# Expert weight pieces issued by two engines in turn instead of one

**Profiler page.** How to read it: one execution, slowest core, us unless ns; L and a number is a source line. 1 busy time by engine, 2 the same in 40 slices (tenths; PEclk the granted TensorE clock), 3 DMA queues, 4 the chain that set the end, 5 groups by cost and what they waited for, 6 DMA issues and landing times.

```text
span 1260.3 us, 16346 instructions
## 1 busy us (share of the span) xinstructions
PE 1195.4 (95%) x7265; PEld 576.0 (46%) x7265; DVE 292.0 (23%) x639; ACT 188.3 (15%) x359; POOL 12.7 (1%) x27
## 2 busy tenths in 40 slices
PE   5999999999999999999999999999898989998986
PEld 4788668876533433434333333334242433333322
DVE  1155473343321111121111111122111111111111
ACT  2363212323210010000010000000000000100002
POOL 1000000100000000000000000000000000000000
PEclk9999999999999999999999999999999999999999
DMA  9451668337999999999999999999999999999994
GB/s 234 113 148 37 216 188 202 102 102 293 408 430 426 427 426 430 426 428 427 429 427 426 429 426 428 426 429 426 428 428 427 428 426 429 427 426 430 426 428 196
DMA packets 82973, 447.80 MB, mean 355 GB/s; under 512 B 13866, under 2 KB 52912, under 8 KB 58192
## 3 DMA queue, kind: packets, MB, share of 16 engines
q1 hardware_dynamic: 72672, 440.19, 85.7%
q0 software_dynamic: 1520, 4.36, 1.1%
q10 hardware_dynamic: 8704, 2.12, 0.8%
HBM read 444.56 MB, written 2.10 MB: 354 GB/s over the span
## 4 chain that ended last, share of the span: by engine, by line
PE 61%; DMA 35%; DVE 2%; ACTq 1%; issue 0%; ACT 0%; SPq 0%; DVEq 0%
DMA ring<-w_gate_up 24%; PE ps L1555 21%; DMA ring<-w_down 10%; PE ps L1575 8%; PE ps L1170 8%; PE ps L1258 4%; PE ps L1542 3%; PE ps L1602 3%; PE ps L1446 2%; PE ps L1245 2%; PE ps L1564 2%; PE ps L1593 1%; ACTq L641 1%; PE ps L1198 1%; PE ps L1585 1%; DMA consts<-cst 1%
## 5 line engine op out<-in xcount | busy, mean ns | idle before, releaser
L1555 PE MATMUL ps<-ring,xT 128*64 128x512 f32 x2048 | 462.5, 597 | 24.4 <-DMA ring<-w_gate_up 23.0
L1555 PEld LDWEIGHTS ps<-ring,xT 128*64 128x64 f32 x2048 | 140.8, 137 | 314.6 <-issue 288.0
L1575 PE MATMUL ps<-ring,aT 128*64 128x512 f32 x1024 | 229.4, 597 | 16.3 <-DMA ring<-w_down 16.3
L1575 PEld LDWEIGHTS ps<-ring,aT 128*64 128x64 f32 x1024 | 73.8, 138 | 168.1 <-issue 147.2
L1120 DVE TENSOR_SCALAR gc<-ps 128x512 f32<-128x512 f32 x32 | 22.1, 691 | 402.1 <-PE ps L1555 402.1
L1170 PE MATMUL ps<-hT,wbuf 128*128 128x256 f32 (+1 forms) x432 | 98.6, 386 | 2.8 <-DVE hT L769 2.8
L1075 DVE TENSOR_TENSOR xT<-ps,vec 128x512 f32<-128x512 f32 x32 | 22.1, 691 | 338.3 <-PE ps L1542 338.3
L1170 PEld LDWEIGHTS ps<-hT,wbuf 128*128 128x128 f32 (+1 forms) x432 | 81.2, 190 | 18.1 <-issue 3.1
L1258 PE MATMUL ps<-hT,wbuf 128*128 128x256 f32 x384 | 85.9, 382 | 0.4 <-ACT mb L602 0.4
L1258 PEld LDWEIGHTS ps<-hT,wbuf 128*128 128x128 f32 x384 | 72.1, 190 | 12.1 <-issue 2.6
L732 ACT ACTIVATE sgm<-gc 128x512 f32<-128x512 f32 x32 | 20.2, 630 | 368.9 <-DVE gc L1120 368.9
(11 more groups left out here) (256 smaller groups left out, 660.9 us busy)
## 6 DMA issues: line engine op xcount, KB each, us to landing
ring<-w_gate_up SPq DMA_DIRECT2D x128, 2048.0 KB, 41.1
ring<-w_down SPq DMA_DIRECT2D x63, 2048.0 KB, 40.9
wbuf<-w_in SPq DMA_DIRECT2D x26, 512.0 KB, 4.2
wbuf<-w_in SPq DMA_DIRECT2D x12, 1024.0 KB, 6.6
wbuf<-w_in SPq DMA_DIRECT2D x2, 2048.0 KB, 9.7
wbuf<-w_out SPq DMA_DIRECT2D x8, 512.0 KB, 4.3
ring<-w_down SPq DMA_DIRECT2D x2, 1024.0 KB, 41.0
xacc<-x SPq DMA_DIRECT2D x2, 512.0 KB, 3.6
```

The costliest lines, as they stand in the source:

```text
L1555: last = mm(bank(GU_BANK + q, 0, 512, slice(64 * half, 64 * half + 64)), x_, w[:, r0 + D * half + 512 * q:r0 + D * half + 512 * (q + 1)], ...
L1575: last = mm(bank(DN_BANK, 0, 512, slice(64 * half, 64 * half + 64)), aT[:, c0:c0 + SLOTS], w[:, D * r + 512 * half:D * r + 512 * (half + 1 ...
```

**Starting point.**

| | before |
|---|---|
| time, median of 3 runs | 1262.27 us |
| time of the profiled execution | 1262.21 us |
| its span in the profile | 1260.3 us |
| TensorE (PE) busy | 1195.4 us, 95% |
| VectorE (DVE) busy | 292.0 us, 23% |
| ScalarE (ACT) busy | 188.3 us, 15% |
| moved by DMA | 447.80 MB, mean 355 GB/s |
| chain that ended last, by engine | PE 61%, DMA 35%, DVE 2%, ACTq 1% |
| granted TensorE clock, mean | 0.995 of full |

**Task.**

```python
h = rms_norm(x); z = h @ w_in                    # combined projection
x = x + (g_a * rwkv7(z) + g_b * gmlp(z)) @ w_out  # both mixers, gated merge
h = rms_norm(x)                                  # 256 tokens
top_v, top_i = top_k(h @ w_router + b_router, 4) # 4 of 32 experts
gates = softmax(top_v)
# for each expert e, over the tokens that chose it:
hgu  = h[tok] @ w_gate_up[e] + b_gate_up[e]      # 1024 x 2048
gate = minimum(hgu[:, 0::2], 7); up = clip(hgu[:, 1::2], -7, 7)
act  = gate * sigmoid(1.702 * gate) * (up + 1)
y    = act @ w_down[e] + b_down[e]               # 1024 x 1024
x = x + sum over the chosen experts of gates * y
y = rms_norm(x)
```

**Modification.** The first ten pieces (the first fill of the ring) are still issued by SyncE. Of the others SyncE issues those with an even number, and ScalarE, on its own DMA queue, those with an odd number. ScalarE waits for the same `pieces_read` count as SyncE would, at three places of its program for an expert: after the copy of `ysl` for the last down piece of expert e - 2 (one odd piece), and before the sigmoid of expert e for its gate-up pieces (two odd pieces); in a further pass, also at its start. The lists of pieces and the issuing function move ahead of the engines' programs.

```diff
+        def weights_into(eng, n):
+            lo = 2 * D * (n == PIECES - 1)
+            eng.dma_start(ring[slot_of(n)][:, lo:lo + pieces[n].shape[-1]], pieces[n]).then_inc(ring_full[slot_of(n)], 16)
+
+        def refilled(p, n):
+            before = n - RING if n >= RING else n + RING * (FILLS[n] - 1) - PIECES
+            return p * PIECES + before + 1
...
             def weights(p, read_count=None):
                 for n in range(RING if read_count is not None else 0, PIECES):
                     if read_count is not None and n == PIECES // 2:
                         read_count()
-                    before = n - RING if n >= RING else n + RING * (FILLS[n] - 1) - PIECES
-                    sp.wait_ge(sm["pieces_read"], p * PIECES + before + 1)
-                    load(n)
+                    if n % 2 == 0:
+                        sp.wait_ge(sm["pieces_read"], refilled(p, n))
+                        weights_into(sp, n)
...
+            def odd_weights(p, ns):
+                for n in ns:
+                    if n % 2 and n < PIECES:
+                        act.wait_ge(sm["pieces_read"], refilled(p, n))
+                        weights_into(act, n)
+
             def moe(p, read_count=None):
                 if read_count is None:
                     last_slots_out(p - 1)
+                    odd_weights(p, range(RING))
                 for e in range(EXPERTS + 1):
+                    freed = gu_piece(e, 0) + RING
                     if e >= 2:
                         n = dn_pieces(e - 2)[-1][0]
                         act.wait_ge(sm["pieces_read"], p * PIECES + n + 1)
                         act_(ysl[:, :], bank(DN_BANK), ACT.Copy).then_inc(sm["ysl_out"], 1)
+                        odd_weights(p, range(freed - 2, freed))
...
+                    odd_weights(p, range(freed, freed + 4))
                     if e < EXPERTS:
                         act.wait_ge(sm["gc_ready"], after(p, e + 1))
                         act_(sgm[:, :], gc[:, :], ACT.Sigmoid, scale=ALPHA).then_inc(sm["sig_done"], 1)
```

More of the change, by code:

```diff
@@ L353, in fill_of @@
             return p * FILLS[n % RING] + (n // RING + 1)
+        gu_v = w_gate_up[0].rearrange("e (k p two) n -> e k p (two n)", p=P, two=2)
+        dn_v = w_down[0].rearrange("e (j p four) n -> e j p (four n)", p=P, four=4)
+        pieces = [gu_v[0, k, :, :] for k in range(KT // 2)]
+        for e in range(1, EXPERTS):
+            pieces += [gu_v[e, k, :, :] for k in range(KT // 2)]
+            pieces += [dn_v[e - 1, j, :, :] for j in range(2)]
+        pieces += [dn_v[EXPERTS - 1, 0, :, :], dn_v[EXPERTS - 1, 1, :, 0:2 * D], dn_v[EXPERTS - 1, 1, :, 2 * D:4 * D]]
+        assert len(pieces) == PIECES and RING % 2 == 0
+        def weights_into(eng, n):
[4 more added lines that the diff above has]
+            return p * PIECES + before + 1
         def more_passes(eng, one_pass):
@@ L406, in _ @@
                 sp.dma_start(unit((k + 4) % 8), w_out[0, k * P:(k + 1) * P, :]).then_inc(unit_sem("o", k), 16)
[L408 to L420, removed]
             for n in range(3):
                 sp.wait_ge(sm["y_done"], n + 2)
-                load(n)
-            load(3)
-            load(4)
+                weights_into(sp, n)
+            weights_into(sp, 3)
+            weights_into(sp, 4)
             sp.wait_ge(sm["m_ready"], KT * NCH)
-            load(5)
-            load(6)
+            weights_into(sp, 5)
+            weights_into(sp, 6)
             sp.wait_ge(sm["out_done"], 2 * TB)
             for n in range(7, RING):
-                load(n)
+                weights_into(sp, n)
             def weights(p, read_count=None):
```

**After the run.** About level: a run takes 0.23% more time than it did.

| | before | after |
|---|---|---|
| time, median of 20 runs each | 1262.62 us | 1265.38 us |
| lowest to highest | 1261.18 to 1264.03 us | 1264.43 to 1267.07 us |
| ratio after to before, 95% interval | | 1.0023 (1.0016 to 1.003) |
| span of the profiled execution | 1260.3 us | 1263.9 us |
| TensorE (PE) busy | 1195.4 us | 1205.0 us |

What follows compares the result with a forecast made beforehand. The prediction took the DMA transfers to bound the kernel where the change acts. It added 1 us for the end to 1262.3 us, giving 1263.3 us, between 1257 and 1270 us.

Steps and rivals of the forecast that it cites:

- A second queue adds no rate: From about 347 us on, the 16 DMA engines are always busy at 426 to 430 GB/s; a second queue only shares them.
- ScalarE's issues cost nothing: ScalarE's added 0.33 us for each of about 90 pieces falls into gaps of 5 to 13 us, off the path.
- When pieces land matters at the end alone: Neighbouring pieces travel side by side, the earlier landing up to 4.9 us later; the ring absorbs this except at the end.
- the tail: At the last two experts' down projections, 7.0 us each, paired landing leaves more work: 0 to 3.5 us, likeliest 1 us.
- One reading: Where the change acts, TensorE is busy in 185 to 191 of each 200 us, otherwise mostly waiting for pieces.

**Why the prediction was near, and which term was too small.**

**A second queue adds no rate: right.** The prediction said that the 16 DMA engines had no free time to give. After the change they still moved 427 or 428 GB/s, and with two queues up to piece 144 of the 193 and one from there on the kernel took 1262.1 us, the time of before. The Trainium skill (DMA: Bandwidth & Descriptors, section "Issuing engines are not separate DMA queues") says that transfers end on the same 16 engines whichever engine starts them and interleave there; the trace agrees: the second queue's share of the engines' time rose from 0.8% to 36.2% and the rate stayed.

**ScalarE's issues cost nothing: right.** That same run let ScalarE issue 67 pieces and was no slower.

**When pieces land matters at the end alone: right in mechanism, too small in size.** The prediction said that two neighbouring pieces now travel side by side, that the earlier of a pair lands up to 4.9 us later, and that the ring absorbs this until the end. The trace shows it: the even pieces 12 to 188 land 5.5 or 5.6 us later than before, 1.1 us of which the profiled execution lost in its start-up, ahead of the change, and the order of the pieces stays. For the tail the prediction put 0 to 3.5 us, 1 us as the likeliest; 2.8 us were measured, and 1265.4 us lies inside the range of 1257 to 1270 us. This is the main cause of the outcome: the odd pieces on the second queue share the engines' rate with even ones that TensorE needs sooner. At the end of the kernel piece 184, the first of the last expert, lands 5.5 us later in the profiled execution (4.4 us without the start-up), while the last piece of all lands at 1247.4 us instead of 1245.6, and of these 1.8 us the start-up has 1.1. Such a delay suffices without a second queue: with SyncE alone and just piece 184 issued behind 185, the kernel took 3.9 us more, and behind 186, 8.6 us more.

**The step that failed** was the place of the tail. The prediction looked at the down projections of the last two experts, 17 us of chain, and at the last byte. The piece that decides, 184, lands 47 us before the end. That the 2.8 us still fall within 0 to 3.5 us is in part luck, since that range was made for other pieces. An expert's six pieces take 29.4 us, and TensorE's work on it about 25.4 us (in the kernel before from 1192.5 to 1221.8 us, less 4.0 us of waits); what it loses at the last expert it can make up only out of the later waits there, and these were 2.65 us. The windows from the landing of piece 184 on show it as bytes, before, then after, then with the odd pieces on ScalarE's queue from piece 145 on only, which took 1273.4 us (first column the window, then its length, last column GB/s):

```profile
1211.00:1246.00 35.00, 31.51 (x148) 10.89 (x150) 3.04 (x4) 4.56 (x8) 0.00 (x0) 1.00 0.86 362
```
```profile
1217.00:1248.00 31.00, 30.50 (x138) 10.83 (x140) 3.05 (x4) 3.08 (x6) 0.00 (x0) 0.95 0.81 342
```
```profile
1222.40:1250.00 27.60, 27.05 (x132) 9.86 (x132) 3.04 (x4) 3.08 (x6) 0.00 (x0) 1.00 0.64 270
```

Time times rate gives 12.7, 10.6 and 7.5 MB still to come: bytes that TensorE did not yet need had gone ahead, one piece's worth (2.1 MB) in the change and two and a half where the second queue opened late and 11 us were lost. The bytes of the whole kernel are the same; what differs is how many of them moved ahead of the piece that TensorE waits for. The end of the transfers does not tell: where 11 us were lost, the last piece landed at 1244.6 us, 1 us earlier than before.

**A cost that the prediction did not have** is the clock after a longer wait. In the profiled execution of the change TensorE waits 2.7 us for piece 184, and the window from 1215 to 1220 us, which holds the end of this wait and the work after it, has a granted clock of 0.69; the first 24 matmuls behind the wait take 7.03 us. With the odd pieces on ScalarE's queue from piece 145 on only they took 5.37 us after a wait just as long, at a full clock. Before the end a lower clock costs nothing. The windows of 200 us show it, before and then after (PEclk is the third number from the end):

```profile
1000.00:1200.00 200.00, 184.86 (x906) 68.31 (x904) 28.55 (x57) 14.82 (x27) 0.00 (x0) 1.00 1.01 428
```
```profile
1000.00:1200.00 200.00, 190.26 (x921) 71.31 (x922) 31.82 (x61) 15.45 (x28) 0.00 (x0) 0.97 1.01 428
```

The granted clock is 0.97 instead of 1.00, the rate the same, and the even pieces keep their lag of 5.5 us. Over the whole execution the same 7265 matmuls were busy 9.6 us longer, at a mean clock of 0.985 instead of 0.995, and the time grew by less. Behind the last wait the clock adds 1.7 us in this execution. Over the runs the time does not follow the mean clock: five of the twenty runs of the change had a mean clock of 0.998 or 0.999 and took 1265.1 to 1266.8 us, four had 0.985 and took 1265.3 to 1266.3 us. How the 2.8 us of the median divide between the late piece and the clock stays open.

**One reading was too wide.** The prediction has TensorE busy in 185 to 191 of each 200 us where the change acts. That holds from 600 us on; from 400 to 600 us the windows of the kernel before show it busy all the time, with the transfers at the same 427 and 428 GB/s. No term of the sum rests on it.

**What to carry to other kernels.**

Where the transfers already run at full rate, a second issuing queue moves no more bytes and changes only when each piece lands, and a ring with one consumer wants its pieces whole, one after another, in the order of use. Look then at the last wait that the chain shows, count the consumer's work behind it, and ask of a change whether the piece of that wait comes earlier or later; the share of busy time will not tell. If two queues are wanted for another reason, going back to one queue for the last 48 of 193 pieces was free here (1262.1 against 1262.15 us).

**What the runs showed of the hardware.**

Opening a second queue beside a full one lets the newcomer overtake. With ScalarE's queue used from piece 145 on only, piece 145 landed 13.8 us after its issue, and piece 144, issued 4.8 us earlier on the full queue, 64.7 us after its own. Over the kernel the medians are 20.4 us against 38.4 us, for gate-up pieces of the same size.

The granted clock fell during the longer waits near the end and came back some us after the work had resumed. With piece 184 two places late TensorE idled 11.1 us, and the windows show (PEclk is the third number from the end):

```profile
1215.00:1220.00 5.00, 0.00 (x0) 0.00 (x0) 0.00 (x0) 0.00 (x0) 0.00 (x0) 0.59 0.99 421
1220.00:1225.00 5.00, 2.33 (x6) 0.85 (x8) 0.00 (x0) 0.00 (x0) 0.00 (x0) 0.50 1.00 426
1225.00:1230.00 5.00, 5.00 (x24) 1.59 (x24) 0.00 (x0) 0.00 (x0) 0.00 (x0) 0.88 1.02 429
```

0.50 is the lower of the clock's two levels, 1.2 of 2.4 GHz.

Transfers of 64 partitions instead of 128 kept the engines as busy (share 1.03) at half the rate, 215 GB/s; both halves together, on two queues, came to 277 GB/s.
